# A two-part, four-layer fp32 network on one core: the row norm moved from the transposes to the evictions

## The diff under test

The transposes take raw `x` (a plain PE transpose, no `diag`). The gain multiplies at the split that follows, and the row's factor is applied later: by ACT as a per-partition scale where a product comes out with tokens on the partitions, by DVE with a broadcast row `rsb` where tokens are the columns. `rsb` is made by two matmuls of an all-ones square with `diag`. In the FFN the gate is multiplied by `rsb` before the SiLU, and the factor of the up half is applied when `y` is added to `x`. Each set of transposes is cut in two halves by feature, one issued inside the stage before, the other inside the first pieces of the new stage. The S5 parameter DMAs move from the ACT queue to the SP (weight) queue, one ahead of each of eight weight pieces of that FFN; the table work on POOL is started two FFN steps later and its sine step one step later. The PE transposes of S5 move from behind the FFN into its step 8. Some tiles are trimmed to make room.

```diff
+            def turn_x(n, g, after):
+                for k in (2 * g, 2 * g + 1):
+                    pe.wait_ge(*wk.turn())
+                    b = wk.fill(("T", n, k))
+                    for j in range(2):
+                        c = (2 * k + j) * P
+                        for t in range(NT):
+                            if k == 2 * g and j == 0:
+                                pe.wait_ge(*after(t))
+                            i = tr(b[:, j * T + t * P:j * T + (t + 1) * P], x[:, t, c:c + P], ident[:])
+                    i.then_inc(*wk.fills(("T", n, k)))
+                    due.append(("T", n, k))
+            def spread_scale(n):
+                pe.wait_ge(S["normed"], ln.next(S["normed"], NT))
+                pe.wait_ge(*acc.turn())
+                b = acc.fill(("rsb", n))
+                for t in range(NT):
+                    i = mm(b[:, t * P:(t + 1) * P], onesq[:], diag[:, t, :], start=True, stop=True)
...
             def out_product(l):
-                for g in range(2):
-                    rows_by(("out", l, g), COLS)
+                rows_by(("out", l, 0), COLS)
+                rows_by(("out", l, 1), COLS, lambda: turn_x(("ffn", l), 0, lambda t: acc.freed(("out", l, 0, t))), (0, NT - 1))
...
+                        if s == NSTEP - 1 and q == 1 and tag < 3:
+                            turn_x(("mix", tag + 1), 0, lambda t: acc.freed(("y", tag, 2 * t)))
...
+                gate_up(0, range(0, KC // 2))
+                turn_x(n, 1, lambda t: acc.freed(("out", tag, 1, t)))
+                gate_up(1, range(0, KC // 2))
+                gate_up(0, range(KC // 2, KC))
+                gate_up(1, range(KC // 2, KC))
+                spread_scale(n)
...
+            def xT_high(n, g, gain):            # ACT
+                for k in (2 * g, 2 * g + 1):
+                    act.wait_ge(*wk.filled(("T", n, k)))
+                    b = wk.bank(("T", n, k))
+                    for j in range(2):
+                        c = 2 * k + j
+                        i = fn(hTh[:, c, :], b[:, j * T:(j + 1) * T], ACT.Identity, scale=vecs0[:, gain + c:gain + c + 1])
...
+            def xT_low(n, g, gain):             # DVE
...
+                        i = stt(hTl[:, c, :], b[:, j * T:(j + 1) * T], vecs0[:, gain + c:gain + c + 1], hTh[:, c, :], ALU.mult, ALU.subtract)
...
+            def to_ffn(l, gain):                # DVE
+                n = ("ffn", l)
+                add_mix(l, 0)
+                split_low(1)
+                xT_low(n, 0, gain)
+                add_mix(l, 1)
+                split_low(1)
+                xT_low(n, 1, gain)
+                split_low(1)
...
                     split_low(1)
+                    for f in chunks:
+                        dve.wait_ge(*wk.filled(("gu", tag, f)))
+                        tt(ga[:, f % 4, :], wk.bank(("gu", tag, f))[:, 0:T], rsb, ALU.mult).then_inc(S["gated"], 1)
...
-                        fn(proj[:, t, c0:c1_], b[:, 0:c1_ - c0], ACT.Copy).then_inc(*acc.frees(("in", l, g, t)))
+                        fn(proj[:, t, c0:c1_], b[:, 0:c1_ - c0], ACT.Identity, scale=scale_of(("mix", l), t)).then_inc(*acc.frees(("in", l, g, t)))
...
-                if l == DEPTH - 1:
-                    act.wait_ge(S["mixed"], ln.next(S["mixed"], DEPTH))
-                    for dst, src in P2:
-                        act.dma_start(dst, src, allow_slow_non_contiguous=True).then_inc(S["s5_params_in"], 16)
...
+                if name[0:2] == ("gu", 1) and 1 <= name[2] <= len(P2):
+                    sp.wait_ge(S["mixed"], DEPTH)
+                    dst, src = P2[name[2] - 1]
+                    sp.dma_start(dst, src, allow_slow_non_contiguous=True).then_inc(S["s5_params_in"], 16)
...
-                if s == 2:
+                if s == 4:
                     act.wait_ge(S["s5_params_in"], 16 * len(P2))
...
-                if s == 4:
+                if s == 5:
                     act.wait_ge(S["s5_arg"], ln.next(S["s5_arg"]))
```

More of the change, by code:

```diff
@@ L548, in rows_by @@
                             i.then_inc(*acc.fills(name + (t,)))
+                        elif t == NT - 1:
+                            piece_used(i)
+                        if between and at == (u, t):
+                            between()
                     if u < KC // per - 1:
-                        piece_used(i)
+                        pass
                     else:
                         W.used(*acc.filled(name + (NT - 1,)))
[L554 to L559, removed]
-                        pe.wait_ge(*wk.turn())
[L561 to L567, removed]
@@ new lines, in ffn, with gate_up @@
+            def ffn(n, tag, between=None):
+                y = {}
+                banks, weights = {}, {}
+                def gate_up(f, part):
+                    if 0 in part:
+                        pe.wait_ge(*wk.turn())
+                        banks[f] = wk.fill(("gu", tag, f))
+                        pe.wait_ge(*W.parts(("gu", tag, f)))
+                        weights[f] = [m.rearrange("p (c h n) -> p c h n", c=KC, h=2) for m in W.pair()]
+                        W.used(*wk.filled(("gu", tag, f)))
+                    b, w = banks[f], weights[f]
+                    for h in range(2):
+                        for c in part:
+                            first, last = h == 0 and c == 0, c == KC - 1
+                            hh, hl = hT_at(c, slice(0, T))
+                            mm(b[:, h * T:(h + 1) * T], w[0][:, c, h, :], hh, start=first, stop=False, skip_group_check=True)
+                            mm(b[:, h * T:(h + 1) * T], w[0][:, c, h, :], hl, start=False, stop=False, skip_group_check=True)
+                            i = mm(b[:, h * T:(h + 1) * T], w[1][:, c, h, :], hh, start=False, stop=last, skip_group_check=True)
+                    if KC - 1 in part:
+                        i.then_inc(*wk.fills(("gu", tag, f)))
@@ L609, in down, with last_half @@
                         W.used(*acc.filled(("y", tag, 3)))
-                for s in range(NSTEP):
+                gate_up(0, range(0, KC // 2))
[4 more added lines that the diff above has]
+                spread_scale(n)
+                for s in range(1, NSTEP):
                     for f in range(FSTEP * s, FSTEP * s + FSTEP):
-                        gate_up(f)
-                    if s >= 1:
-                        down(s - 1)
+                        gate_up(f, range(KC))
+                    down(s - 1)
+                    if between and s == 8:
+                        between()
                 down(NSTEP - 1)
+            def last_half(l):
+                return lambda: turn_x(("mix", l), 1, lambda t: acc.freed(("y", l - 1, 2 * t + 1)))
             pe.wait_ge(S["ident_in"], 16)
@@ L638, in other_vectors, with s5_turns @@
                 mm(b[0:NH, :], relb[:], onehot, start=True, stop=True).then_inc(*wk.fills(("line",)))
+            def s5_turns():
+                pe.wait_ge(S["s5_pad"], ln.next(S["s5_pad"]))
+                for r in range(2):
+                    pe.wait_ge(*wk.turn())
+                    b = wk.fill(("bbT", r))
+                    for k in range(4):
+                        i = tr(b[:, k * P:(k + 1) * P], bpad[r][:, 4 * k:4 * k + 4, :].rearrange("p i n -> p (i n)"), ident[:])
+                    i.then_inc(*wk.fills(("bbT", r)))
+                    pe.wait_ge(*wk.turn())
+                    b = wk.fill(("cT", r))
+                    for k in range(4):
+                        i = tr(b[:, k * P:(k + 1) * P], cpad[r][:, k, :], ident[:])
+                    i.then_inc(*wk.fills(("cT", r)))
             for l in range(DEPTH):
-                hT_of(("mix", l))
                 if l == 0:
+                    for g in range(2):
+                        turn_x(("mix", 0), g, lambda t: (S["x_in"], 16))
                     other_vectors()
                 def in_panel(g):
-                    rows_by(("in", l, g), IN_COLS[g][1] - IN_COLS[g][0])
+                    rows_by(("in", l, g), IN_COLS[g][1] - IN_COLS[g][0], last_half(l) if l and g == 3 else None, (0, 0))
                 def ret_score(h):
@@ L840, in _, with even_part @@
                 out_product(l)
-                ffn(("ffn", l), l)
-                if l == DEPTH - 1:
[L844 to L858, removed]
+                ffn(("ffn", l), l, s5_turns if l == DEPTH - 1 else None)
+            banks, weights = {}, {}
+            def even_part(g, q, part):
+                if 0 in part:
+                    pe.wait_ge(*acc.turn())
+                    banks[g, q] = acc.fill(("even", g, q))
+                    pe.wait_ge(*W.parts((("even", g), q)))
+                    weights[g, q] = [m.rearrange("p (c n) -> p c n", c=KC) for m in W.pair()]
+                    W.used(*acc.filled(("even", g, q)))
+                b, w = banks[g, q], weights[g, q]
+                for k in range(2):
+                    for c in part:
+                        hh, hl = hT_at(c, slice(0, T))
```

(139 more changed lines are left out.)

200 lines of the change are left out of this document (98 added, 102 removed).

## The program it belongs to

```python
def rms_norm(x, gain):
    y = x * lax.rsqrt(jnp.mean(x * x, axis=-1, keepdims=True) + EPS)
    return y * gain
...
h = rms_norm(x, attn_norm[l])
proj = h @ w_in[l]                  # 1024 x 3218; then retention, sparse attention, gMLP
x = x + mix @ w_out[l]
h = rms_norm(x, ffn_norm[l])
gate, up = jnp.split(h @ w_gate_up[l], 2, axis=-1)      # 2816 columns each
x = x + (jax.nn.silu(gate) * up) @ w_down[l]
```

## Where the time went without the edit

| | before |
|---|---|
| time, median of 3 (lowest to highest) | 1594.12 us (1592.2 to 1595.83) |
| span of the profiled execution | 1593.6 us |
| PE busy | 1439.2 us (90%), 8688 matmuls |
| DVE busy | 856.6 us (54%) |
| ACT busy | 618.1 us (39%) |
| POOL busy | 199.5 us (13%) |
| DMA | 212.06 MB, 133 GB/s mean, queue 1 at 42.6% of 16 engines |
| chain that ended last | PE 78%, DVE 10%, DMA 3%, ACT 3%, issue 2% |

### Profiler output for the unedited kernel

How to read it: one execution, slowest core, us unless ns; L and a number is a source line. 1 busy time by engine, 2 the same in 40 slices (tenths; PEclk the granted TensorE clock), 3 DMA queues, 4 the chain that set the end, 5 groups by cost and what they waited for, 6 DMA issues and landing times.

```text
span 1593.6 us, 20677 instructions
## 1 busy us (share of the span) xinstructions
PE 1439.2 (90%) x8688; PEld 1258.2 (79%) x8688; DVE 856.6 (54%) x1016; ACT 618.1 (39%) x835; POOL 199.5 (13%) x210
## 2 busy tenths in 40 slices
PE   6699999999999989799998894498999989899998
PEld 5588678999978767699997882268999876699997
DVE  4263525444456254344568658936566635466555
ACT  3322424433443233255433451025445425354543
POOL 0010000000001010004897004400000000000000
PEclk9886569999999655899999997689999999999999
DMA  7542114665543301455665330054665524456561
GB/s 251 168 121 78 32 48 141 182 187 185 181 156 80 121 27 53 93 155 181 181 190 168 108 105 0 1 159 132 197 186 174 186 67 148 115 148 184 171 198 67
DMA packets 257532, 212.06 MB, mean 133 GB/s; under 512 B 26222, under 2 KB 220031, under 8 KB 257440
## 3 DMA queue, kind: packets, MB, share of 16 engines
q1 hardware_dynamic: 244266, 206.91, 42.6%
q10 hardware_dynamic: 13174, 3.83, 1.4%
HBM read 208.10 MB, written 2.62 MB: 132 GB/s over the span
## 4 chain that ended last, share of the span: by engine, by line
PE 78%; DVE 10%; DMA 3%; ACT 3%; issue 2%; SPq 1%; ACTq 1%; POOL 1%; DVEq 0%; POOLq 0%
PE work L514 10%; PE accum L514 10%; PE work L516 10%; PE work L515 10%; PE accum L515 10%; PE accum L516 10%; DMA wraw<-in_w_in 3%; DVE wpair L1624 2%; PE accum L813 2%; PE work L782 2%; DVE arena L2059 2%; PE work L690 1%; PE work L564 1%; ACT wpair L1107 1%; PE work L793 1%
## 5 line engine op out<-in xcount | busy, mean ns | idle before, releaser
L1624 DVE TENSOR_TENSOR wpair<-wraw,wpair 128x2048 fp32r<-128x2048 f32 (+1 forms) x187 | 439.2, 2351 | 414.3 <-ACT wpair L1107 414.2
L1107 ACT ACTIVATE wpair<-wraw 128x2048 fp32r<-128x2048 f32 (+1 forms) x187 | 355.3, 1901 | 383.0 <-PE work L516 156.4
L514 PE MATMUL work<-hTh,wpair 128*128 128x256 f32 x1408 | 399.0, 283 | 5.9 <-DVE hTl L1632 4.9
L516 PE MATMUL work<-hTh,wpair 128*128 128x256 f32 x1408 | 398.2, 283 | 0.0
L515 PE MATMUL work<-hTl,wpair 128*128 128x256 f32 x1408 | 398.2, 283 | 0.0
L514 PEld LDWEIGHTS work<-hTh,wpair 128*128 128x128 f32 x1408 | 269.8, 192 | 8.1 <-DVE hTl L1632 6.5
L515 PEld LDWEIGHTS work<-hTl,wpair 128*128 128x128 f32 x1408 | 269.8, 192 | 2.7 <-issue 1.1
L516 PEld LDWEIGHTS work<-hTh,wpair 128*128 128x128 f32 x1408 | 269.9, 192 | 0.0
L514 PE MATMUL accum<-wpair,hTh 128*128 128x512 f32 (+2 forms) x416 | 169.6, 408 | 29.7 <-DVE wpair L1624 19.3
L1445 POOL TENSOR_SCALAR rs<-ss 128x1 f32<-128x1 f32 (+5 forms) x29 | 7.0, 241 | 1285.5 <-ACT rows L1097 919.2
L515 PE MATMUL accum<-wpair,hTh 128*128 128x512 f32 (+2 forms) x416 | 167.0, 401 | 0.0
(11 more groups left out here) (356 smaller groups left out, 1721.3 us busy)
## 6 DMA issues: line engine op xcount, KB each, us to landing
wraw<-in_w_gate_up SPq DMA_DIRECT2D x88, 512.0 KB, 5.1
wraw<-in_ffn_w_in SPq DMA_DIRECT2D x88, 512.0 KB, 5.0
wraw<-in_w_in SPq DMA_DIRECT2D x24, 1024.0 KB, 5.2
wraw<-in_w_down SPq DMA_DIRECT2D x22, 1024.0 KB, 4.9
wraw<-in_ffn_w_out SPq DMA_DIRECT2D x22, 1024.0 KB, 4.9
wraw<-in_even_w_in SPq DMA_DIRECT2D x10, 1024.0 KB, 5.2
wraw<-in_w_out SPq DMA_DIRECT2D x8, 1024.0 KB, 6.4
wraw<-in_even_w_out SPq DMA_DIRECT2D x4, 1024.0 KB, 5.1
```

The costliest lines, as they stand in the source:

```text
L514: mm(dst, still[0], move[0], start=start, stop=False)
L516: return mm(dst, still[1], move[0], start=False, stop=stop)
L1107: fn(W.pair(k)[0], W.source(k), ACT.Copy).then_inc(S["w_high"], 1)
L1624: tt(lo, W.source(k), hi, ALU.subtract).then_inc(S["w_low"], 1)
```

## Expected

TensorE, busy for 90% of the span, was taken to set the time. Terms summed to 57 us gained and 16 lost, about 41 net, giving 1553 us, range 1537 to 1575.

## Measured

The edit saved 0.9% of the run time.

| | before | after |
|---|---|---|
| time, median | 1594.12 us | 1582.85 us |
| lowest to highest | 1591.84 to 1603.23 (7 runs) | 1577.09 to 1589.77 (7 runs) |
| ratio, 95% interval | | 0.991 (0.9883 to 0.9937) |
| span of the profiled execution | 1593.6 us | 1581.8 us |
| PE busy | 1439.2 us, 8688 matmuls | 1431.9 us, 8580 matmuls |

The kernel is about 0.9% faster: 14 us by the ratio, 11 us by the two medians. The forecast was 1553 us.

A forecast was written before the change was run, and what follows sets the result against it.

The forecast's parts named there:

- with the factor not needed until the eviction, nearly all waiting should go: At the eight passages between stages, TensorE's waiting nearly all goes: 6 us gained per passage, 48 us for eight.
- 10.1 us of passage, 3.7 of them transposes: Into layer 2's FFN: 10.1 us from DVE's last add to the first gate matmul, 3.7 us of it estimated as transposes.
- the norm chain is simply too long: Follow-up rival at FFN starts: TensorE's wait only moves, and time stays within 4 us of 1583; no chance given.
- the clock costs the time by itself: Follow-up rival in the FFNs: the clock is granted less in any case, so FFN time stays; no size or chance given.
- moving them gives 7 us back: Ahead of layer 1's FFN: moving eight parameter DMAs off ACT, which stood 11.08 us, gains 7 us.
- 16 transposing matmuls stay, 3.7 us: In the passage into layer 2's FFN: the 16 transposing matmuls remain, estimated at 3.7 us from 12 that took 2.83.
- At the start some 2 us more: At the start of the kernel: a further gain of some 2 us.
- The S5 tables will end inside the passage: Into layer 2: tables start 17 us later, end ahead of POOL's norm and meet a DVE split; 6 us lost.
- The gate multiply in the last step, 3 us: In the last step of each FFN: the extra gate multiply loses 3 us.
- the forecast's way to 1605 us: Slower case, 0.05: small-element transfers and late tables starve splits; gate multiply delays 44 FFN steps by over 1 us each.
- 4 us for DVE's evictions in the even mixer: Before a DVE-bound S5: DVE takes over evictions of three even panels, six of about 0.7 us; 4 us lost.
- 3 us for the parameters on the weight queue: On the weight queue: carrying the S5 parameter transfers there loses 3 us.

## Looking back

### Why the prediction was wrong

**The direction was right, the size was not.** Forecast: 1553 us, a gain of 41; measured: 1582.85 us, ratio 0.991, a gain of 14. The forecast range, 1537 to 1575, does not hold the result.

**The step that failed: "with the factor not needed until the eviction, nearly all waiting should go", 6 us in each of eight passages.** It took the eviction for something nobody waits for. In the four FFNs that is false. The first gate/up product can't be evicted before the factor is there, and the change takes the work banks in an order (turned `x`, turned `x`, gate/up 0, turned `x`, turned `x`, gate/up 1, gate/up 2 in a ring of four) in which gate/up 2 needs exactly that bank. TensorE finished gate/up 1 and the ones matmuls (those that make `rsb`) and then waited 4.1, 4.1, 6.5 and 6.5 us for the norm, the SiLU and DVE's product to pass: 21.1 us, plus 79 matmuls at half the pace behind the waits (one every 0.21 us in place of 0.12), over 7 us. In the passage into layer 2's FFN, 4.6 us of waits and 3.84 us of transposes before became two lots of 0.87 us of transposes, 0.46 us of ones matmuls, 6.5 us of this wait and some 2 us of slow matmuls.

In the mixers the step holds in part: layer 1's mixer took 9 us less and the even mixer 9.6 (of which some 2 are S5 transposes moved out of it), but the odd mixer only 1.3, and the first stage ended 1.9 us later than before (247.2 against 245.3; a run with the same instructions there ended it at 244.8).

**This is the main cause, and it is shown.** With the second half of the transposes issued before the first gate/up product, and nothing else changed, the kernel took 1559.59 us (ratio 0.9769), 22.5 us less than the changed kernel, and the four waits were gone; the FFNs of layers 0 and 3 then took 7.4 and 7.3 us less than before the change. With the order of the banks kept and one 2.29 us weight split taken out of the chain that frees the bank, it took 1573.65 us (0.9839), 11 us less, and the waits fell from 21.1 to 12.3 us. With that split only moved within the chain it took 1582.39 us (0.9914), unchanged. Time follows the chain to that bank. The Trainium skill's page "Perfetto Trace Analysis", section "Optimizing Tensor Performance", asks that independent matmul groups rotate through PSUM banks so that one's eviction overlaps the next group's matmuls. The trace agrees, with a limit: here the groups did rotate, through a ring of four, and the overlap was only one gate/up product once transposes were put between two of them, so 21.1 us of waits stayed.

**"10.1 us of passage, 3.7 of them transposes" was misread, and two errors cancelled.** The forecast took its 6 us per passage from 10.1 us between the last add before layer 2's FFN and the first gate matmul. That matmul is the thirteenth; the first starts 7.9 us behind the add, and TensorE waited 4.6 us in all, not 6.4. In exchange the transposes, which the forecast kept at 3.7 us, fell from 3.84 to 1.74. Together 6.7 us could go there, less 0.46 for the ones matmuls. That this is close to the 6 us is luck. So is it that the kernel with both repairs of order (the transposes first, and the S5 copies ahead of a split, told below) took 1550.83 us, a gain of 44 where 41 had been forecast: the terms behind the two numbers differ.

**Rivals.** That the norm chain is simply too long falls: with the transposes first DVE's freeing product still starts 6.6 us behind the start of the ones matmuls, and TensorE runs through to the first down product. That the clock costs the time by itself falls too: around the third gate/up product of layer 3 the changed kernel was granted 0.86 over 24 us, and with the wait gone the same stretch of work was granted 1.00, that is 2.4 GHz. Ahead of the wait its matmuls started every 0.12 us and behind it every 0.21: TensorE fell to the lower clock behind its idle time, not ahead of it.

**The parameter transfers, "moving them gives 7 us back": right.** Alone on the kernel before they gave 7.5 us (ratio 0.9953, 0.9926 to 0.9979), and ACT's 11.08 us of standing in their issue became 2.96 us of waiting for an add.

**"16 transposing matmuls stay, 3.7 us": mis-sized.** The estimate came from plain transposes of another stage that ran at a granted clock of 0.50 (16 of them in 3.67 us). At a granted clock of 1.00 the plain transposes of the change take 0.87 us for eight, 1.74 us for a passage. This helped by about 2 us per passage.

**"At the start some 2 us more": nothing came of it.** The first product started 3.2 us earlier (17.7 against 21.0 us), but by its third weight piece it stood where it had stood before (49.9 and 50.0 us), waiting for a weight split both times. Between 21 and 69 us the chain of waits holds 42.9 us of transfers of the first mixer's weights before and 42.8 after: the start is paced by their arrival.

**"The S5 tables will end inside the passage": wrong for the changed kernel.** They began 18 us later by the clock (730.6 against 712.7; the diff moves them by two FFN steps, the forecast counted one) but ran through without the 20.77 us that POOL had waited for the sine step, and ended at 859.2, 19.7 us before the next norm. With the transposes first and the S5 copies early they still ended 9.2 us before it. On the kernel before, with the parameter transfers moved alone, the tables ended right at the next norm. The stretched DVE splits were where they had been, late in that FFN: TensorE's waits there were 4.82 and 4.05 us, against 1.62 and 4.39 before.

**Not in the sum at all: the S5 transposes put into step 8.** They take all four work banks, and DVE had a split (3.98 us, stretched beside POOL's tables) ahead of its copies; TensorE waited 4.93 us. With the copies ahead of the split, on top of the transposes first, the kernel took 1550.83 us, 7.5 us less by the ratios, whose intervals overlap. It is the same fault as the main one: an eviction placed late in front of a short ring. Layer 1's FFN took 215.2 us before the change and 219.8 after it, although the parameter transfers had left its path; with both faults repaired it took 208.5.

**"The gate multiply in the last step, 3 us"** did not show as such: the waits for DVE's low part of the hidden rows total 6.4 us after and 5.8 us before. For the same reason the forecast's way to 1605 us, a delay of over 1 us in each of 44 FFN steps, did not come.

**Terms that no run isolates:** 4 us for DVE's evictions in the even mixer, and 3 us for the parameters on the weight queue. The even mixer as a whole took 9.6 us less, and the transfers alone gave what was forecast with nothing taken off.

**Left open.** The odd mixer gained only 1.3 us in the profile (layer 2's FFN and the odd mixer together: 312.3 before, 313.8 after). Part of it is a stretch near its end with the granted clock at about half of full, at a point where the profile before shows 1.00. The run that moved only the parameter transfers, with the old passages, shows such a stretch too, and the run with DVE's split moved within the chain, with the new passages, shows 1.00 there and only 0.66 some 10 us later; so the new passages don't decide it. What does was not tried. In the 10 us ahead of the fall TensorE was busy for 4.37 and 4.06 of each 5 us after, and at the same point of the profile before, where no fall came, for 4.36 and 4.06. The windows give their length, then the busy us of PE, PEld (TensorE's weight loads), DVE, ACT and POOL, the granted clock, the DMA share and GB/s; after first, then the run with the parameter transfers alone:

```profile
1335.00:1340.00 5.00, 3.68 (x18) 2.66 (x18) 4.86 (x11) 1.74 (x7) 0.00 (x0) 0.85 0.74 209
1340.00:1345.00 5.00, 5.00 (x15) 2.93 (x14) 2.20 (x8) 1.74 (x6) 0.00 (x0) 0.50 0.75 212
```

```profile
1340.00:1345.00 5.00, 4.98 (x18) 3.08 (x18) 4.02 (x8) 1.74 (x6) 0.00 (x0) 0.69 0.85 239
1345.00:1350.00 5.00, 5.00 (x18) 3.66 (x18) 2.54 (x8) 1.33 (x5) 0.00 (x0) 0.50 0.60 164
```

### What to carry to other kernels

When a factor is moved from before a product to its eviction, the product's PSUM bank is held until the factor arrives: write down the order in which the banks of the ring are taken, and ask which product is the first to need that one back. Work slipped between two products (here four banks of transposes and S5 matrices) shortens that distance. And when a wait vanishes from one line of the profile, look for a new releaser of about the same total before counting it as won.

### What the runs showed that was not expected

A plain transpose takes half the matmul records of the product with a diagonal that it replaces. Rows of the groups of instructions, before and then after, with count, busy us and mean ns:

```profile
L564 PE MATMUL work<-diag,x 128*128 128x128 f32 x256 | 40.3, 327 | 25.8 <-DVE diag L1636 25.6
```

```profile
L550 PE MATMUL work<-ident,x 128*128 128x128 f32 x128 | 18.1, 288 | 0.7 <-DVE x L1754 0.7
```

The same 128 blocks of `x` take 256 matmul records as products with `diag` and 128 as transposes, 40.3 and 18.1 us busy. Part of the difference is the clock, since the products with `diag` often ran behind idle time. At a granted clock of 1.00, 16 blocks were 3.84 us busy as products and two lots of 1.04 as transposes. The Trainium skill's page "Perfetto Trace Analysis", section "Optimizing Tensor Performance", says to use a transpose and not a standard matmul, since transposes have logic that skips the arithmetic. The rows agree that the transpose is the cheaper one, in float32; why, they do not show.

Splits of 2.29 us on DVE grew to 12.25 us for two while POOL worked on tables of 128x2048, in the kernel after (and 12.32 in the kernel before). The Trainium skill's page "SBUF — State Buffer", section "SBUF: two separate sides", describes a port pair shared by DVE and GpSimd that one instruction holds to its end. The rows fit this, but do not show it: no run here took POOL's work away. The forecast had counted on this stretch, with 6 us for a split.
